# Attention stage: values and transposed probabilities as split three-product matmuls, softmax normalization on ScalarE, the first head's weights split in the selection stage

### Which function is being tuned?

```python
def dsa_mixer(h, rel_bias, w_in, g_cq, g_ckv, w_uq, w_uk, w_uv, w_qi, w_o):
    ...
    q = (c_q @ w_uq).reshape(B, T, A_HEADS, A_HEAD_DIM)
    q_lat = jnp.einsum('bthd,hdc->bthc', q, w_uk) * (A_HEAD_DIM ** -0.5)
    ...
        _, sel = lax.top_k(score, n_sel)
    ...
        logits = (jnp.einsum('bqhc,bqkc->bqhk', qb_lat, kv_sel).astype(jnp.float32)
                  + bias.astype(jnp.float32))
        logits = jnp.where((dist >= 0)[:, :, None, :], logits, -jnp.inf)
        p = jax.nn.softmax(logits, axis=-1).astype(kv_sel.dtype)
        return jnp.einsum('bqhk,bqkc->bqhc', p, kv_sel)
    ...
    o = jnp.einsum('bthc,hcv->bthv', o_lat, w_uv).reshape(B, T, A_HEADS * A_V_DIM)
    return o @ w_o
```

### What was edited?

Values (`ckv` times `w_v`) and probabilities times values become `three_products` of fp32r parts. For this ScalarE rounds the value projection and the transposed probabilities to their hi parts on the way out of PSUM, and VectorE subtracts these from PSUM to get the lo parts. The scaling by the inverse sum moves from VectorE to ScalarE. The sum ckv_hi + ckv_lo at the head of the stage is dropped. The weights of the first head are loaded and split in the selection stage, in buffers at the right end of SBUF.

```diff
@@ -170,7 +170,7 @@
 ROWS = QT - FIRST_SCORED
-def select_keys(c, d, score, mask):
+def select_keys(c, d, score, mask, heads):
@@ -214,10 +214,12 @@
         final_s, above_s, kept_s, thr_s, signed_s, ranked_s, left_s, tied_s, pen_s, rows_s, diag_s = (
             c.sem(n) for n in ("final_step", "above_counted", "kept", "thr_ready", "signed", "ranked", "left_done",
                                "tied", "penalties", "rows_made", "diag_masked"))
+        head_loaded, head_hi = c.sem("head_loaded"), c.sem("head_hi")
         m = Modulation(c, st, d, 16, 48)
         with nc.Block() as block:
             @block.sync
             def _(sp):
+                sp.dma_start(heads.raw[:, :], d["w_heads"][0]).then_inc(head_loaded, 16)
                 m.loads(sp)
             @block.tensor
@@ -248,6 +250,8 @@
                 for i in range(LAST):
                     count(i)
+                act.wait_ge(head_loaded, 16)
+                nc.scalar.copy(heads.hi[:, :], heads.raw[:, :]).then_inc(head_hi, 1)
                 act.wait_ge(rows_s, 2)
                 for n, qt in enumerate(order):
                     signs(n, qt)
@@ -405,6 +409,18 @@
                         then(nc.gpsimd.tensor_tensor(nxt[:, :], now[:, :], s["step"][:, :], ALU.subtract))
                         then(nc.gpsimd.tensor_scalar(raised[i % 2][:, :], now[:, :], 1.0, None, ALU.mult))
                     pool.sem_inc(next_s, 1)
+                pool.wait_ge(head_hi, 1)
+                then(nc.gpsimd.tensor_tensor(heads.lo[:, :], heads.raw[:, :], f32(heads.hi[:, :]), ALU.subtract))
+
+
+class HeadWeights:
+
+
+    def __init__(self, c, st):
+        c.sb_right(st, "wo_place", [P, 2 * KT * P])
+        self.raw = c.sb_right(st, "wh_raw", [P, 6 * P])
+        self.hi = c.sb_right(st, "wh_hi", [P, 6 * P], F32R)
+        self.lo = c.sb_right(st, "wh_lo", [P, 6 * P], F32R)
 class BiasWindows:
@@ -987,7 +1003,7 @@
     return cq_hi, cq_lo, ckv_hi, ckv_lo, mask, window, score
-def attention(c, d, cq_hi, cq_lo, ckv_hi, ckv_lo, mask, window, o, wo_raw):
+def attention(c, d, cq_hi, cq_lo, ckv_hi, ckv_lo, mask, window, o, wo_raw, heads):
@@ -1004,26 +1020,24 @@
     ROUNDS, TILES, AHEAD = HEADS // 2, 2 * QT, 2
     NEAR, PROBS, PT, HALVES = 4, 4, 2, 2
     with ExitStack() as st:
-        raw = c.sb(st, "wh_raw", [P, 6 * P])
-        w_hi = c.sb(st, "wh_hi", [P, 4 * P], F32R)
-        w_lo = c.sb(st, "wh_lo", [P, 4 * P], F32R)
-        w_v = c.sb(st, "wh_v", [P, 2 * P])
-        ckv = c.sb(st, "ckv", [P, 2, T])
+        raw, w_hi, w_lo = heads.raw, heads.hi, heads.lo
         proj_hi = [c.sb(st, f"proj_hi{b}", [P, 2, T], F32R) for b in range(2)]
         proj_lo = [c.sb(st, f"proj_lo{b}", [P, 2, T], F32R) for b in range(2)]
-        proj_v = [c.sb(st, f"proj_v{b}", [P, T]) for b in range(2)]
+        v_hi = [c.sb(st, f"v_hi{b}", [P, T], F32R) for b in range(2)]
+        v_lo = [c.sb(st, f"v_lo{b}", [P, T], F32R) for b in range(2)]
         near = [c.sb(st, f"near{i}", [P, 2 * P]) for i in range(NEAR)]
         prob = [c.sb(st, f"prob{i}", [P, T]) for i in range(PROBS)]
-        pt = [c.sb(st, f"pt{i}", [P, T]) for i in range(PT)]
+        pt_hi = [c.sb(st, f"pt_hi{i}", [P, T], F32R) for i in range(PT)]
+        pt_lo = [c.sb(st, f"pt_lo{i}", [P, T], F32R) for i in range(PT)]
         top_far, top, neg_top, total, inv = (c.sb(st, n, [P, QT]) for n in ("top_far", "top", "neg_top", "total", "inv"))
         ring = [c.ps(st, f"ring{i}", [P, 2, 512]) for i in range(2)]
         turned = c.ps(st, "turned", [P, T])
         out = [c.ps(st, f"head_out{i}", [P, 512]) for i in range(HALVES)]
         wo_loaded, w_loaded, w_hi_s, w_lo_s, full, free, proj_hi_s = (c.sem(n) for n in (
             "wo_first_loaded", "wh_loaded", "wh_hi", "wh_lo", "ring_full", "ring_free", "proj_hi_done"))
-        near_s, far_top_s, neg_s, exp_s, inv_s, prob_s, turned_s, pt_s, pv_s, out_s, ckv_s = (
-            c.sem(n) for n in ("near_done", "far_top_done", "neg_top_done", "exp_done", "inv_done",
-                               "prob_done", "turned_done", "pt_done", "pv_done", "out_copied", "ckv_summed"))
+        near_s, far_top_s, neg_s, exp_s, inv_s, prob_s, turned_s, pt_hi_s, pt_s, pv_s, out_s, v_hi_s = (
+            c.sem(n) for n in ("near_done", "far_top_done", "neg_top_done", "exp_done", "inv_done", "prob_done",
+                               "turned_done", "pt_hi_done", "pt_lo_done", "pv_done", "out_copied", "v_hi_done"))
         order = [(0, "proj", n) for n in range(3)]
         for hh in range(2):
@@ -1061,7 +1075,6 @@
         with nc.Block() as block:
             @block.sync
             def _(sp):
-                sp.dma_start(raw[:, :], d["w_heads"][0]).then_inc(w_loaded, 16)
                 with sp.Fori(1, HEADS) as h:
                     sp.wait_ge(w_lo_s, h)
                     sp.dma_start(raw[:, :], d["w_heads"][h]).then_inc(w_loaded, 16)
@@ -1073,8 +1086,7 @@
             def _(pool):
                 def weights(i, hh):
                     pool.wait_ge(w_hi_s, i * 2 + (hh + 1))
-                    nc.gpsimd.tensor_tensor(w_lo[:, :], raw[:, 0:4 * P], f32(w_hi[:, :]), ALU.subtract)\
-                        .then_inc(w_lo_s, 1)
+                    nc.gpsimd.tensor_tensor(w_lo[:, :], raw[:, :], f32(w_hi[:, :]), ALU.subtract).then_inc(w_lo_s, 1)
                 count = pool.alloc_register("near_count")
@@ -1097,10 +1109,7 @@
                             weights(i + 1, 0)
                         near_part(i, m // QT, m % QT)
-                for k in range(2):
-                    nc.gpsimd.tensor_tensor(ckv[:, k, :], f32(ckv_hi[:, k, :]), f32(ckv_lo[:, k, :]), ALU.add)\
-                        .then_inc(ckv_s, 1)
-                weights(0, 0)
+                pool.sem_inc(w_lo_s, 1)
                 rounds(pool, body)
             @block.tensor
@@ -1118,9 +1127,10 @@
                     if n == 2:
                         for j in range(QT):
                             for k in range(2):
-                                mm = nc.tensor.matmul(ring[u % 2][:, j // 4, (j % 4) * P:(j % 4 + 1) * P],
-                                                      ckv[:, k, j * P:(j + 1) * P], w_v[:, k * P:(k + 1) * P],
-                                                      start=(k == 0), stop=(k == 1))
+                                s, ks = slice(j * P, (j + 1) * P), slice((4 + k) * P, (5 + k) * P)
+                                mm = three_products(nc, ring[u % 2][:, j // 4, (j % 4) * P:(j % 4 + 1) * P],
+                                                    ckv_hi[:, k, s], ckv_lo[:, k, s], w_hi[:, ks], w_lo[:, ks],
+                                                    k == 0, k == 1)
                         mm.then_inc(full, 1)
                         return
                     x_hi, x_lo = (cq_hi, cq_lo) if n == 0 else (ckv_hi, ckv_lo)
@@ -1157,8 +1167,8 @@
                         pe.wait_ge(out_s, i * 4 + (2 * hh + qt // 4 + 1))
                     for j in range(qt + 1):
                         s = slice(j * P, (j + 1) * P)
-                        mm = nc.tensor.matmul(out[qt // 4][:, (qt % 4) * P:(qt % 4 + 1) * P], proj_v[hh][:, s],
-                                              pt[qt % PT][:, s], start=(j == 0), stop=(j == qt))
+                        mm = three_products(nc, out[qt // 4][:, (qt % 4) * P:(qt % 4 + 1) * P], v_hi[hh][:, s],
+                                            v_lo[hh][:, s], pt_hi[qt % PT][:, s], pt_lo[qt % PT][:, s], j == 0, j == qt)
                     mm.then_inc(pv_s, 1)
                 def body(i, last):
@@ -1169,7 +1179,6 @@
                             times_v(i, (m - 1) // QT, (m - 1) % QT)
                     times_v(i, 1, QT - 1)
-                pe.wait_ge(ckv_s, 2)
                 for m in range(AHEAD):
                     ahead(0, m, False, project, logits)
                 rounds(pe, body)
@@ -1177,9 +1186,8 @@
             @block.scalar
             def _(act):
                 def weights(i, hh):
-                    act.wait_ge(w_loaded, i * 32 + 16 * (hh + 1))
-                    nc.scalar.copy(w_v[:, :], raw[:, 4 * P:6 * P])
-                    nc.scalar.copy(w_hi[:, :], raw[:, 0:4 * P]).then_inc(w_hi_s, 1)
+                    act.wait_ge(w_loaded, i * 32 + 16 * hh)
+                    nc.scalar.copy(w_hi[:, :], raw[:, :]).then_inc(w_hi_s, 1)
                 def project(i, hh):
                     for n in range(2):
@@ -1188,7 +1196,10 @@
                         nc.scalar.activation(proj_hi[hh][:, n, :].rearrange("p (a b) -> p a b", a=2),
                                              ring[u % 2][:, :, :], ACT.Copy, scale=SCALE if n == 0 else 1.0)\
                             .then_inc(proj_hi_s, 1)
-                    act.wait_ge(full, i * PER + (place[hh, "proj", 2] + 1))
+                    u = place[hh, "proj", 2]
+                    act.wait_ge(full, i * PER + (u + 1))
+                    nc.scalar.copy(v_hi[hh][:, :].rearrange("p (a b) -> p a b", a=2), ring[u % 2][:, :, :])\
```

(54 more changed lines are left out.)

### Where does the old version spend its time?

The page is one execution under the profiler, slowest core; times in us unless marked ns, Lnnn a source line. Parts: engine busy times, 40 slices in busy tenths (PEclk is TensorE's granted clock), DMA queues, the critical chain, the costliest instruction groups (busy, mean ns, idle before and its releaser), DMA issues. The chain is left out here.

```text
span 2375.9 us, 31093 instructions
## 1 busy us (share of the span) xinstructions
PE 2209.5 (93%) x10909; PEld 1877.4 (79%) x10909; DVE 1781.1 (75%) x2931; ACT 1136.8 (48%) x1948; POOL 421.4 (18%) x418
## 2 busy tenths in 40 slices
PE   8989699998999999999999989789989999999996
PEld 5779688886887788887887979667878788788875
DVE  7699766665689987876789585573789987658797
ACT  5478655445353343334444563484553333554442
POOL 2122222222430122220001212003321111000002
PEclk9985599999999999999999999799999999999997
DMA  9014200004443332239431101002345534755431
GB/s 379 22 63 155 80 14 14 31 1 152 128 155 125 122 132 103 98 116 332 155 94 42 45 27 36 18 1 89 106 169 219 197 146 181 276 168 164 135 92 71
DMA packets 93097, 276.38 MB, mean 116 GB/s; under 512 B 11136, under 2 KB 15648, under 8 KB 89120
## 3 DMA queue, kind: packets, MB, share of 16 engines
q1 hardware_dynamic: 85472, 226.64, 28.5%
q10 hardware_dynamic: 7488, 47.98, 4.9%
HBM read 208.19 MB, written 66.39 MB: 116 GB/s over the span
## 5 line engine op out<-in xcount | busy, mean ns | idle before, releaser
L158 PE MATMUL banks<-f_hi,f_w_hi 128*128 128x512 f32 x608 | 238.0, 391 | 4.9 <-DVE f_w_lo L3884 3.6
L159 PE MATMUL banks<-f_lo,f_w_hi 128*128 128x512 f32 x608 | 237.2, 390 | 0.0
L160 PE MATMUL banks<-f_hi,f_w_lo 128*128 128x512 f32 x608 | 237.1, 390 | 0.0
L3415 ACT CAST f_w_hi<-f_raw 128x512 fp32r<-128x512 f32 x173 | 107.6, 623 | 256.0 <-PE banks L160 190.6
L1985 ACT CAST w_hi<-w_raw 128x512 fp32r<-128x512 f32 x152 | 94.1, 622 | 230.2 <-PE set L160 99.5
L158 PE MATMUL set<-gate_hi,w_hi 128*128 128x512 f32 x420 | 164.6, 392 | 4.0 <-issue 3.2
L159 PE MATMUL set<-gate_lo,w_hi 128*128 128x512 f32 x420 | 163.9, 390 | 0.0
L160 PE MATMUL set<-gate_hi,w_lo 128*128 128x512 f32 x420 | 163.9, 390 | 0.0
L158 PE MATMUL set<-b_hi,w_hi 128*128 128x512 f32 x384 | 150.9, 393 | 5.8 <-DVE w_lo L2315 5.8
L3095 POOL TENSOR_TENSOR f_w_lo<-f_raw,f_w_hi 128x512 fp32r<-128x512 f32 x64 | 95.1, 1488 | 335.3 <-ACT f_w_hi L3415 335.3
L160 PE MATMUL set<-b_hi,w_lo 128*128 128x512 f32 x384 | 150.4, 392 | 0.0
(11 more groups left out here) (577 smaller groups left out, 6129.7 us busy)
## 6 DMA issues: line engine op xcount, KB each, us to landing
gates<-x ACTq DMA_DIRECT2D x25, 1536.0 KB, 5.9
w_raw<-in_w_ff SPq DMA_DIRECT2D x53, 512.0 KB, 3.6
gate_raw<-gates SPq DMA_DIRECT2D x105, 256.0 KB, 2.8
f_gate_raw<-gates SPq DMA_DIRECT2D x70, 256.0 KB, 2.8
ada<-in_ada_w SPq DMA_DIRECT2D x32, 512.0 KB, 3.5
f_raw<-in_f_w_v SPq DMA_DIRECT2D x26, 512.0 KB, 3.5
f_raw<-in_f_w_u SPq DMA_DIRECT2D x25, 512.0 KB, 3.8
down_raw<-in_w_ff SPq DMA_DIRECT2D x18, 512.0 KB, 4.3
```

The source lines that it names most:

```text
L158: nc.tensor.matmul(out, w_hi, x_hi, start=start, stop=False)
L159: nc.tensor.matmul(out, w_hi, x_lo, start=False, stop=False)
L160: return nc.tensor.matmul(out, w_lo, x_hi, start=False, stop=stop)
L3415: nc.scalar.copy(w_parts(n)[0][:, :], source(n)).then_inc(w_hi_s, 1)
```

### How fast was the old version?

| | |
|---|---|
| median of 3 runs | 2378.28 us (2377.05 to 2380.7) |
| profiled execution: time / span | 2377.78 us / 2375.9 us |
| TensorE matmul busy, whole span | 2209.5 us (93%) |
| VectorE / ScalarE / GpSimd busy, whole span | 1781.1 (75%) / 1136.8 (48%) / 421.4 us (18%) |
| attention, first to last matmul | about 293.8 to 551.4 us |
| within it, 330 to 540 us (210 us): TensorE / VectorE / ScalarE / GpSimd busy | 191.2 / 133.8 / 106.3 / 47.2 us |
| granted TensorE clock of that stretch | 1.00, but 0.94 from 420 to 450 us |

### What was expected?

The prediction took TensorE to bound the attention stage: +46 us of added matmul work, -6 us from the earlier start and -10 us of transpose waits sum to +30 us, so 2408 us, range 2390 to 2424 us.

### Did it help?

Run time went up by 1.8%.

The changed kernel takes 2420.29 us (median of 4 runs, 2418.1 to 2422.99), the one before 2378.16 us in the runs beside it (2377.05 to 2380.7): a ratio of 1.0176, 95% interval 1.0159 to 1.0194, slower by 42.1 us. The profiled span went from 2375.9 to 2420.8 us.

A forecast was written before the change was run, and what follows sets the result against it.

The forecast's parts named there:

- TensorE sets the pace in this stage: Attention stage: TensorE is busy 191 of the 210 us between 330 and 540 us, so its added work counts one for one.
- The size of that work: Value projections and probabilities times values: 416 products at 0.11 us more each, +46 us, all on the path.
- bound by its weight load and not by its columns: 128-wide fp32r matmuls on TensorE: one starts 0.11 us after another, so three take about 0.33 us in place of 0.218.
- The rival: Three products take no longer than two plain passes, nearly all waits go: about 2354 us; chance of faster by over 0.2%: 0.05.
- The earlier start of the stage: Head of attention stage: first matmul no longer waits for first head's weight load and split nor ckv's sum, -6 us.
- half of the 21.4 us: Transposes in the attention stage waiting for VectorE's scaled probabilities: about half of this wait goes, -10 us.
- the longer TensorE work per tile hides more of the round trip: Attention stage tiles: longer TensorE work covers more of the transposes' wait, a reason given for the -10 us.

### Why was the prediction right, and where one term was not?

The change turned 416 plain float32 products (288 of probabilities with values, 128 in the value projections) into three fp32r matmuls each and made the kernel 42 us slower, 2420.3 from 2378.2 us. The main cause is the third weight load that each of these products costs TensorE, the engine that sets the attention stage. Two numbers show it. In the stage TensorE has 416 more matmul records and is busy 283.2 in place of 235.0 us, while its idle time hardly moves (20.7 from 23.3 us). And the kernel before with one further matmul behind each of these 416 products, on a tile of zeros that is filled once, is slower by 43.8 us (2422.5 us): a loss of this size without any other part of the change. Its stage is 40.9 us longer where that of the changed kernel is 45.6 us longer; the 5 us between them come with the rest of the change, are 3.6 us of busy time and 1.1 us of idle time, and no run took them apart.

Point by point, with the forecast at 2408 us and a range of 2390 to 2424 us:

- That TensorE sets the pace in this stage, so that its extra work counts in full: right. 48.2 us of busy time made the stage 45.6 us longer.
- The size of that work, 416 x 0.11 = +46 us: right within the spread, +48.2 us, 0.116 us a product.
- That a 128-wide fp32r matmul is bound by its weight load and not by its columns: right. With the two cross products cut to 16 of 128 columns, three matmuls still take 0.33 us (361.79 to 362.12 us, granted clock 1.00), as three on 128 columns do in the changed kernel (296.92 to 297.25 us, 1.00). And behind a 128-wide matmul whose weights were loaded under a wider one, the next starts after 0.06 us and not 0.11 (296.63 and 296.69 us in the changed kernel), so the price is that of the load and not a fixed one of every matmul. At the lower level, 0.50, the run with narrow cross products shows about 0.21 us from one load to the next (499.53, 499.74 and 499.96 us).
- The rival, that a repeated hi operand costs no second load, so that the kernel gets faster (2354 us): fell. The two matmuls that share a weight tile start 0.11 us apart like the others, and each has its own load record.
- The earlier start of the stage, -6 us, as the first head's weights are ready when it begins: right. 293.75 to 288.69 us is -5.1 us, as the last instructions of the selection stage before it come 0.7 us later.
- That half of the 21.4 us in which transposes wait for scaled probabilities goes, -10 us: wrong, and this is 7 of the 12 us between forecast and measurement. The idle time in the stage fell by 2.6 us only (23.3 to 20.7), and the transposes still wait 17.8 us, now for the subtraction that frees the single transposed tile (16.4 us) and hardly for the scaled probabilities. I had reasoned that the longer TensorE work per tile hides more of the round trip through exponential, inverse and scaling. It does so only at the long tiles: with a third matmul alone, the waits ahead of tiles of four and more blocks of 128 keys fell from 7.8 to 3.7 us, those ahead of tiles of one to three blocks went from 13.7 to 14.1 us. Where the longest waits stand, next to no work was added: at the start of a pair of heads TensorE makes no product with the values between the first tile's transposes and the second's, which in the last pair wait 1.65 us with or without the third matmul, and a product of a single block ahead of the third's. In the changed kernel, with the scaling moved too, the short tiles wait 8.4 us, but the long ones 9.2 us, and the subtraction ends nearly all of these waits. Moving the scaling to ScalarE alone took 3 us off the waits (21.6 to 18.3 us).

The longer chain, a copy on ScalarE and then a subtraction on VectorE before the single transposed tile is free again, is real, but the changed kernel hides most of it. With one of the three products left out (the matmul count of before) the kernel took 2394.9 us where the count alone would have given 2375: 14 us of the 46 became idle time, and the rest of the missing gain goes with a clock of 0.94 in place of 0.97. Without the subtraction for the lo parts as well, the ratio to the kernel before fell from 1.0087 to 1.0041. So undoing the third product is not enough: the subtraction between two transposes is worth 11 us there, and with only one product the stage is still as long as before (258.5 and 258.3 us). The moved scaling by itself was a small gain (2372.3 us, ratio 0.9986, interval 0.9975 to 0.9997), and so is the earlier start; together, 3 us and 5 us, they are far below the 46 us.

What stays open: why the clock is lower in the runs with one or two products, and which part of the change makes the last 5 us of its stage. That the waits at short tiles outlive the added work because little is added there was read from two timelines; no run lengthened the work at the short tiles.

### What carries over to other kernels?

At 128 columns count matmuls and their weight loads, not columns or passes by name: three fp32r matmuls are three loads (0.33 us in the changed kernel), and a plain float32 product is two (0.218 us in the kernel before), so the split into three products costs TensorE half as much again. A 512-wide fp32r matmul starts 0.23 us after the one before (294.11 and 294.34 us in the changed kernel, granted clock 1.00), longer than the 0.11 us of a load; but what a plain float32 product costs at that width, and so whether the split pays there, no run here shows. Before moving work between helper engines, see whether the wait is a queue or a round trip: taking 47 us off VectorE moved the waits by 3 us.

### What did the runs show of the hardware?

- A plain float32 product on 128 columns left two matmul records and two weight loads: 576 of each for the 288 products of probabilities with values in the kernel before. An fp32r product and a transpose left one of each: 288 records and 288 loads for `pt_hi,v_hi`, and 288 of both for the transposes, in the changed kernel.
- Matmul records overlap: in the changed kernel they are 0.27 and 0.28 us long and start 0.11 us apart (296.81 and 296.92 us).
- A weight tile that the next matmul uses again is loaded again (ckv_hi in the changed kernel, loads at 296.41 and 296.64 us). The matmuls of such a pair start 0.11 us apart (296.92 and 297.03 us), and each has a load record of its own.
- The same matmuls on fewer columns ran at a lower clock. With the cross products (832 of the 2016 matmuls of the stage) on 16 columns TensorE was busy 97% of the stage (367.6 of 378.7 us), and the granted clock was 0.73, alternating between the levels 1.00 and 0.50 of full speed (of the 378 stretches of 1 us from 290 to 668 us, 159 show 1.00 and 196 show 0.50); with the same 2016 matmuls on all columns it was busy 93% and the clock was 0.97. The kernel took 71 us longer for less arithmetic.
- At the lower level the distance from one weight load to the next doubles too: with the cross products on 16 columns, the three products that take 0.33 us at 1.00 (361.79 to 362.12 us) take 0.64 us at 0.50 (499.60 to 500.24 us).
- Less work did not bring a steadier clock: over the stage it was 0.97 with three products, 0.94 with two, 0.92 with one, and 0.91 with two and without the subtraction.
